# The down product of a mixture-of-experts step from rounded parts alone, and late experts' token lists from a table in DRAM

## The edit

All 256 hidden channels go through rounded parts, so the down product of half the columns is six rounded passes instead of one f32 product and three rounded passes. w2 is rounded whole, into one buffer instead of two. From the 13th expert on, no one-hot tile is made: 32 indirect DMAs put each token into a table in DRAM, which is read back once and transposed, and GpSimd copies each expert's column. The weights of the choices stand as 64 more columns behind each row of tokens in DRAM and are gathered with it. The diff, cut to its core:

```diff
-        hid_hi = [LS[:, 3072 + s * FC * P:3072 + s * FC * P + P] for s in range(2)]
-        dn_first_hi = [LS[:, 7168 + s * D:7168 + (s + 1) * D] for s in range(2)]
-        dn_first_lo = [TS[:, 6 * UPW + s * DNW:6 * UPW + s * DNW + D] for s in range(2)]
+        hid_hi = [LS[:, HID_AT + s * F:HID_AT + (s + 1) * F] for s in range(2)]
+        hid_lo = [LS[:, HID_LO_AT + s * F:HID_LO_AT + (s + 1) * F] for s in range(2)]
+        dn_hi_part = LS[:, 7168:7168 + DNW]
+        dn_lo_part = [TS[:, 6 * UPW + s * DNW:6 * UPW + (s + 1) * DNW] for s in range(2)]
...
+            eng.wait_ge(xg_zero, 1)
+            eng.wait_ge(wr_in, 32)
+            eng.dma_start(table.rearrange("(p n) a -> p (n a)", p=P), fill).then_inc(wr_in, 16)
             load_up(1, 1)
+            eng.wait_ge(weights, 1)
+            eng.dma_start(hf_rows.rearrange("(t p) n -> p t n", p=P)[:, :, D:XW], ww).then_inc(hf_stored[0], 16)
...
             def split_dn(e, s, extra=False):
                 w = 1 if extra else s % 2
                 eng.wait_ge(dn_in[w], landed(e, s, extra))
-                if extra:
+                if not isinstance(e, int) or e >= 1:
                     eng.wait_ge(dn_full, HALVES * e)
-                elif not isinstance(e, int) or e >= 2:
-                    eng.wait_ge(dn_full, HALVES * (e - 1))
-                act.activation(dn_first_hi[w], wdn[w][:, 0, :], ACT.Copy).then_inc(dn_hi, 1)
+                act.activation(dn_hi_part, WD[:, w, :], ACT.Copy).then_inc(dn_hi, 1)
 
             def hidden_evac(e, s):
                 eng.wait_ge(ht_full, e + 1)
                 if not isinstance(e, int) or e >= 2:
                     eng.wait_ge(dn_full, HALVES * (e - 1))
-                act.activation(hid_hi[s % 2], PS[:, 4, 0:P], ACT.Copy).then_inc(ht_evac, 1)
-                act.activation(hTe[:, s % 2, 1, :], PS[:, 4, P:2 * P], ACT.Copy).then_inc(ht_evac, 1)
+                act.activation(hid_hi[s % 2], PS[:, 4, 0:F], ACT.Copy).then_inc(ht_evac, 1)
 
             def down_evac(e, s):
                 if not isinstance(e, int) or e >= 2:
 
                     eng.wait_ge(scattered[s % 2], scatters_before(e, s))
-                eng.wait_ge(dest_done, 2 * e + 2)
+                eng.wait_ge(weight_done, e + 1)
...
+            def codes():
+
+                ch.mark(v.tensor_scalar(shift, cnt, float(P), float(P * (NE - 1)), ALU.mult, ALU.add))
+                ch.mark(v.tensor_scalar(first_code, slots[:, 0, 0:NE], float(P), 1.0, ALU.mult, ALU.add))
+                ch.mark(v.tensor_scalar(beyond, SL, P - 0.5, None, ALU.is_ge))
+                ch.sync()
+                ch.mark(v.scalar_tensor_tensor(out=shift, in0=slots[:, 0, 0:NE], scalar=-float(P), in1=shift, op0=ALU.mult, op1=ALU.add))
+                ch.link(v.tensor_tensor(code, SL, first_code.unsqueeze(1).to_broadcast([P, NT, NE]), ALU.add))
+                ch.link(v.tensor_tensor(beyond, beyond, shift.unsqueeze(1).to_broadcast([P, NT, NE]), ALU.mult))
+                ch.link(v.tensor_tensor(code, code, beyond, ALU.add))
+                ch.link(v.tensor_tensor(code, code, mk, ALU.mult))
+                for t in range(NT):
+                    ch.mark(v.max(code8[:, t, :], code[:, t, :]))
+                ch.sync()
+                v.tensor_scalar(codeu, code8.rearrange("p t k -> p (t k)"), -1.0, None, ALU.add).then_inc(codes_done, 1)
+
+            def table_columns():
+                eng.wait_ge(table_T, 1)
+                v.tensor_copy(tab, PS[:, 5, 0:2 * VEXP]).then_inc(table_done, 1)
...
-                eng.wait_ge(ht_evac, 2 * e + 2)
-                v.tensor_tensor(hid_lo[:, s % 2, :], PS[:, 4, 0:P], hid_hi[s % 2], ALU.subtract).then_inc(ht_lo, 1)
+                eng.wait_ge(ht_evac, e + 1)
+                v.tensor_tensor(hid_lo[s % 2], PS[:, 4, 0:F], hid_hi[s % 2], ALU.subtract).then_inc(ht_lo, 1)
 
             def split_dn_lo(e, s, extra=False):
                 w = 1 if extra else s % 2
                 eng.wait_ge(dn_hi, e + 1)
-                v.tensor_tensor(dn_first_lo[w], wdn[w][:, 0, :], dn_first_hi[w], ALU.subtract).then_inc(dn_lo, 1)
+                v.tensor_tensor(dn_lo_part[w], WD[:, w, :], dn_hi_part, ALU.subtract).then_inc(dn_lo, 1)
...
-            def turn(e, s, first=False, left=U + 1, listed=None):
-                if left > 4:
-                    if isinstance(e, int) and e + 4 >= NE:
-                        one_hot(e + 4, s, *listed[e + 4 - NE])
-                    else:
-                        one_hot(e + 4, s)
-                if left > 3:
+            def turn(e, s, first=False, left=U + 1):
+                early_step = isinstance(e, int) and e < FIRST
+                if early_step and e + 4 < FIRST:
+                    one_hot(e + 4, s)
+                if early_step and e + 3 < FIRST:
                     indices(e + 3, (s + 3) % U)
                 if left > 1:
                     x_lo(e + 1, (s + 1) % U)
+                if early_step and e == FIRST - 3:
+                    table_columns()
                 if not first:
                     hidden_low(e - 1, (s - 1) % U)
                 if left > 1:
                     split_up_lo(e + 1, (s + 1) % U, halves=(0,))
+                if first:
+                    codes()
                 if not first:
                     split_dn_lo(e - 1, (s - 1) % U)
                 if left == 1:
@@ -1594,38 +1633,31 @@
                 act_mul(e, s)
                 if left > 1:
                     split_up_lo(e + 1, (s + 1) % U, halves=(1,))
-                dest(e, s)
-
-            for s in range(U - 1):
-                turn(s, s, first=(s == 0))
+                if early_step:
+                    dest(e, s)
...
             def gather(e, s):
-                eng.wait_ge(ix_done, 2 * e + 2)
                 if not isinstance(e, int) or e >= 2:
                     eng.wait_ge(tx_full, HALVES * (e - 1))
+                    eng.wait_ge(weight_done, e - 1)
+                if isinstance(e, int) and e < FIRST:
+                    eng.wait_ge(ix_done, 2 * e + 2)
+                else:
+                    eng.wait_ge(table_done, 1)
+                    g.tensor_copy(ixg[:, s % 2:s % 2 + 1], tab[:, bass.ds(e, 1)]).then_inc(ix_done, 1)
+                    eng.wait_ge(ix_done, FIRST + 1 + e)
                 eng.sem_inc(pool_ready, 1)
                 g.indirect_dma_start(xg[:, s % 2, :], None, hf_rows,
                                      bass.IndirectOffsetOnAxis(ap=ixg[:, s % 2:s % 2 + 1], axis=0),
                                      bounds_check=T - 1, oob_is_err=False).then_inc(gathered[s % 2], 16)
 
+            def weight(e, s, expert=None, extra=False):
+
+                eng.wait_ge(gathered[s % 2], 16 * (e // 2 + 1) if isinstance(e, int) else (e - s) * 8 + 16 * (s // 2 + 1))
+                if extra:
+                    eng.wait_ge(y_evac0, e - 1)
+                    eng.wait_ge(y_evac1, e - 1)
+                elif not isinstance(e, int) or e >= U:
+                    eng.wait_ge(y_evac0, e - (U - 1))
+                    eng.wait_ge(y_evac1, e - (U - 1))
+                g.tensor_copy(wgt[:, s:s + 1], xg[:, s % 2, bass.ds(D + (e if expert is None else expert), 1)]).then_inc(weight_done, 1)
+                if not isinstance(e, int) or e >= FIRST:
+                    eng.wait_ge(scattered[s % 2], scatters_before(e, s) - (0 if extra else 16))
+                    g.tensor_copy(ixd[:, s:s + 1], tab[:, bass.ds(e + VEXP, 1)]).then_inc(dest_done, 1)
+
             def scatter(e, s):
+                eng.wait_ge(dest_done, e + 1)
...
+            def table_rows(n):
+                t, k = divmod(n, TOPK)
+                eng.sem_inc(pool_ready, 1)
+                g.indirect_dma_start(table, bass.IndirectOffsetOnAxis(ap=codeu[:, n:n + 1], axis=0),
+                                     rowd[:, t, k, :], None,
+                                     bounds_check=VEXP * P - 1, oob_is_err=False).then_inc(table_in, 16)
+
+            eng.wait_ge(xg_zero, 2)
             for r in range(2):
-                eng.wait_ge(hf_stored[r], 16 * NT // 2)
+                eng.wait_ge(hf_stored[r], 16 * NT // 2 + 16 * (1 - r))
             gather(0, 0)
             gather(1, 1)
+            weight(0, 0)
             gather(2, 2)
-
-            def turn(e, s, first=False, left=U):
+            weight(1, 1)
+
+            def turn(e, s, first=False, left=U, listed=None):
                 if left > 3:
                     gather(e + 3, (s + 3) % U)
+                if left > 2:
+                    weight(e + 2, (s + 2) % U, listed[e + 2 - NE] if isinstance(e, int) and e + 2 >= NE else None)
                 if not first:
                     scatter(e - 1, (s - 1) % U)
 
-            for s in range(U):
-                turn(s, s, first=(s == 0))
-            with eng.Fori(1, NE // U - 1) as i:
+            ROWS = 6
+            for e in range(FIRST):
+                turn(e, e % U, first=(e == 0))
+                if e == 1:
+                    eng.wait_ge(codes_done, 1)
```

(151 more changed lines are left out.)

120 lines of the change are left out of this document (64 added, 56 removed).

## What the kernel has to compute

```python
order = jnp.argsort(e_flat)                      # (token, choice) pairs by expert
row_token = jnp.zeros((P,), jnp.int32).at[dest].set(t_sorted)
xbuf = hf[row_token].reshape(nblk, M, D)         # blocks of M = 128 tokens, D = 1024

def expert_block(args):
    xb, e = args
    return (jax.nn.silu(xb @ w1[e]) * (xb @ w3[e])) @ w2[e]   # 1024 -> 256 -> 1024

ybuf = lax.map(expert_block, (xbuf, blk_expert)).reshape(P, D)
y_routed = jax.ops.segment_sum(ybuf[dest] * w_sorted[:, None], t_sorted, num_segments=T)
```

## Where the time went without the edit

| | |
|---|---|
| time, median of 3 | 1072.31 us (1071.15 to 1074.74) |
| profiled execution | 1068.97 us, its span 1067.4 us |
| PE / DVE / ACT busy | 93% / 78% / 64% of the span |
| stretch 640 to 720 us: PE, DVE, ACT busy | 79.81, 67.69, 61.04 of 80 us |
| the same stretch: granted clock, DMA share, GB/s | 1.00, 0.92, 356 |
| stretch 880 to 960 us: DMA share, GB/s | 0.97, 384 |
| chain of waits: loads of w2 for every other step start at | 627.11, 647.58, 667.55, 687.33 us |

### Profiler output for the unedited kernel

How to read it: one execution, slowest core, us unless ns; L and a number is a source line. 1 busy time by engine, 2 the same in 40 slices (tenths; PEclk the granted TensorE clock), 3 DMA queues, 4 the chain that set the end, 5 groups by cost and what they waited for, 6 DMA issues and landing times.

```text
span 1067.4 us, 15388 instructions
## 1 busy us (share of the span) xinstructions
PE 996.9 (93%) x4634; PEld 750.4 (70%) x4635; DVE 830.9 (78%) x1376; ACT 686.6 (64%) x1011; POOL 153.5 (14%) x159
## 2 busy tenths in 40 slices
PE   5999786989988999999999999999999999988896
PEld 4887465877446777777777777777777777766475
DVE  6636889543868788888888888888888888876896
ACT  5323887312136777777777777877877877766546
POOL 1001110000011121221221221221221212211000
PEclk9999999789999999999999999999999999999999
DMA  6422011415037999999998989988998999997871
GB/s 197 165 80 79 22 58 40 197 39 211 7 139 290 352 359 373 378 367 372 381 356 356 364 350 358 362 349 352 344 352 351 347 360 373 391 388 300 348 304 79
DMA packets 69522, 290.61 MB, mean 272 GB/s; under 512 B 22384, under 2 KB 22896, under 8 KB 43376
## 3 DMA queue, kind: packets, MB, share of 16 engines
q1 hardware_dynamic: 50192, 255.54, 62.2%
q0 software_dynamic: 19008, 33.60, 8.3%
q10 hardware_dynamic: 288, 1.05, 0.4%
HBM read 286.97 MB, written 38.80 MB: 305 GB/s over the span
## 4 chain that ended last, share of the span: by engine, by line
PE 36%; DMA 28%; DVE 19%; ACT 9%; issue 5%; SPq 2%; DVEq 0%; ACTq 0%; POOLq 0%
DMA WD<-in_w_dram 24%; DVE ul L1449 6%; ACT uh L931 4%; PE PS L1834 4%; PE PS L1836 4%; PE PS L1835 4%; PE PS L2115 3%; DMA RU<-in_w_dram 3%; PE PS L2094 3%; PE PS L2092 3%; PE PS L2093 3%; SPq L614 2%; PE PS L2188 1%; PE PS L2079 1%; DVE mx L1258 1%
## 5 line engine op out<-in xcount | busy, mean ns | idle before, releaser
L1449 DVE TENSOR_TENSOR ul<-RU,uh 128x2048 fp32r<-128x2048 f32 x132 | 302.0, 2288 | 70.4 <-ACT uh L931 70.4
L931 ACT ACTIVATE uh<-RU 128x2048 fp32r<-128x2048 f32 x132 | 253.6, 1923 | 8.1 <-issue 7.6
L2092 PE MATMUL PS<-ul,xgh 128*128 128x512 f32 x528 | 212.4, 402 | 0.0
L2094 PE MATMUL PS<-uh,xgl 128*128 128x512 f32 x528 | 206.6, 391 | 0.0
L2093 PE MATMUL PS<-uh,xgh 128*128 128x512 f32 x528 | 205.3, 389 | 0.0
L980 ACT ACTIVATE WK<-PS,wgt 128x512 f32<-128x512 f32 x132 | 90.9, 688 | 112.9 <-PE PS L2121 112.9
L1762 POOL DMA_INDIRECT routed<-WK,ixd x66 | 66.8, 1012 | 512.0 <-ACT WK L980 287.7
L2115 PE MATMUL PS<-WD,WK 128*128 128x512 f32 x264 | 134.8, 592 | 3.8 <-issue 1.9
L2094 PEld LDWEIGHTS PS<-uh,xgl 128*128 128x128 f32 x528 | 99.1, 188 | 22.1
L2093 PEld LDWEIGHTS PS<-uh,xgh 128*128 128x128 f32 x528 | 99.4, 188 | 19.2
L2092 PEld LDWEIGHTS PS<-ul,xgh 128*128 128x128 f32 x528 | 99.9, 189 | 18.2
(11 more groups left out here) (293 smaller groups left out, 1625.8 us busy)
## 6 DMA issues: line engine op xcount, KB each, us to landing
RU<-in_w_dram SPq DMA_DIRECT2D x132, 1024.0 KB, 8.4
WD<-in_w_dram SPq DMA_DIRECT2D x66, 1024.0 KB, 12.9
TL<-routed SPq DMA_DIRECT2D x16, 1024.0 KB, 12.8
wraw<-in_w_in_dram SPq DMA_DIRECT2D x20, 512.0 KB, 5.5
wraw<-in_w_out_dram SPq DMA_DIRECT2D x8, 512.0 KB, 3.3
TL<-in_w_ple_gate_dram SPq DMA_DIRECT2D x2, 2048.0 KB, 10.9
h<-in_x_dram SPq DMA_DIRECT2D x4, 512.0 KB, 7.6
swu<-in_ws_dram SPq DMA_DIRECT2D x2, 1024.0 KB, 7.1
```

Of the source, the lines that this page charges most:

```text
L931: act.activation(up_half(uh[w][:, :], g), up_half(RU[:, w, :], g), ACT.Copy).then_inc(up_hi, 1)
L1449: v.tensor_tensor(up_half(ul[w][:, :], g), up_half(RU[:, w, :], g), up_half(uh[w][:, :], g), ALU.subtract).then_inc(up_lo, 1)
L2092: pe.matmul(up_bank(s % 2), xh, up_cols(ul[w][:, :], c), start=(c == 0), stop=False)
L2094: mm = pe.matmul(up_bank(s % 2), xl, up_cols(uh[w][:, :], c), start=False, stop=(c == KC - 1))
```

## Measured

New time over old: 1.063, so slower.

The kernel takes 1141.43 us (median of 4 runs, 1133.54 to 1147.73) against 1073.53 us before: the ratio is 1.063, with a 95% interval of 1.055 to 1.071. It is slower by 68 us. The profiled execution is the slowest of the four, 1147.73 us, its span 1146.0 us.

A forecast was written before the change was run, and what follows sets the result against it. The prediction took a ring through w2's low part to bound each step at about 10.6 us, 0.56 more than before. Over 64 steps that is 36 us, plus 1 for table and routing: 1109 us, range 1088 to 1126.

The forecast's parts named there:

- the ring in the loop: Per step, transposes through ScalarE, VectorE's low parts and waiting passes: about 10.6 us, with a new TensorE wait for w2's low part.
- The term for the token table: 32 small table writes and the weights' store ahead of the first gather, against shorter routing: 0 to 5 us, taken as 1.
- the loop's term: Steps of the loop 0.56 us longer than before, over 64 steps: 36 us.
- TensorE would save 0.46 us a step: Six rounded passes save about 0.36 us, dropped index sums some 0.1; TensorE's work alone gives 9.55 us, but w2's low parts decide.
- The extra ScalarE time would lie beside the ring: ScalarE's additional time in a step was held to run beside the ring, adding nothing to the step.
- DMA get slack: In the loop, DMA was claimed to gain slack; no size given.
- The other side, 1043 us: Strongest opposing case: ScalarE and VectorE get ahead, TensorE's 0.46 us a step counts in full, 1043 us; faster given 0.10.

## Looking back

### Why the prediction was wrong

The forecast was 1109 us (1088 to 1126), slower; measured were 1141.4 us. The direction and the ring in the loop were right. The term for the token table was mis-sized by 29 us, and that alone puts the time outside the range; the loop's term was a few us too small.

**The main cause.** With the down product changed alone, the kernel takes 1114.9 us, 40.4 us more than before, and a late step 10.76 us in place of 10.07. With the table and the weight columns alone it takes 1104.8 us, 30.3 us more; the first eight steps take 109.0 us in place of 84.1. With the down product alone and ScalarE's and VectorE's roundings of w2 cut back to half of its columns it takes 1067.3 us. So the larger part of the loss is the rounding of all of w2 ahead of the passes that need it, and the smaller one the token table, of which GpSimd's 32 writes by themselves cost 18 us.

**TensorE would save 0.46 us a step, and this would not show.** Right. Twelve passes of 0.23 us replaced two f32 products and six passes. With the down product alone and those roundings halved, the late step (one of the 52 behind the first eight) stayed at 10.07 us: ScalarE waited for w2 about once a step, and the loads of weights took TensorE's place. They were close to setting the pace before the change too, when ScalarE waited for w2 37 times between 480 and 960 us, for 29.0 us.

**The ring: transposes, ScalarE, VectorE's low parts, and the passes that need them.** Right, and right in size. Forecast was a step of 10.6 us with a new wait of TensorE; a turn whose w2 had landed in time takes 10.48 us (from 664.21 to 674.69), and TensorE waited 39.8 us for the low part between 480 and 960 us.

**The extra ScalarE time would lie beside the ring, and DMA get slack.** This is the first step that failed, and it cost little. DMA did get slack (0.88 of the time busy between 480 and 960 us, against 0.93 before), but not in every turn, and where w2 lands late the extra ScalarE time is not beside the ring. A late step is 10.84 us in the mean, not 10.48: 13 of 52 took 11.2 us or more, against 4 before. In 9 of the 13 w2 came late. The chain of such a turn is load, then 1.92 us of ScalarE, then 2.29 of VectorE, then the passes, where it was 1.07 and 1.22 us:

```profile
754.17 1.91 ACT L994 ACTIVATE LS<-WD 128x2048 fp32r<-128x2048 f32 x1 [1.75 <-DMA WD<-in_w_dram]
756.11 2.29 DVE L1502 TENSOR_TENSOR TS<-WD,LS 128x2048 fp32r<-128x2048 f32 x1 [1.37 <-ACT LS L994]
756.18 0.70 PE L2205 MATMUL PS<-LS 128*128 128x512 f32 x2 [0.93 <-issue]
```

The other 4 stand right behind such a turn, and TensorE's granted clock was at 1.2 GHz for a part of that stretch (0.85 in the mean from one rounding of w2 to the next). Why w2 came late stays open. Two rows of windows of the changed kernel, the last two numbers being the DMA share and GB/s and ahead of them the granted clock:

```profile
755.00:760.00 5.00, 2.96 (x10) 1.93 (x9) 3.89 (x3) 3.63 (x4) 2.77 (x2) 0.88 0.86 350
760.00:765.00 5.00, 5.00 (x24) 4.10 (x23) 2.56 (x4) 3.21 (x6) 2.13 (x3) 0.78 0.62 225
```

That the high part counts is shown by two runs: with only the low part of the whole change halved a late step was still 10.51 us, and TensorE waited 28.7 us ahead of its first pass instead; with both halved, and without the table, it was 10.07. In all, the down product cost 40.4 us where the forecast had 36 for the loop.

**The table and the routing, "0 to 5 us", taken as 1.** This is the step that put the time outside the range. It cost 30.3 us by itself. The prediction set the 32 writes off against the shorter routing and gave no reading of GpSimd's queue; over the span before, that engine was busy for only 14%. But the writes stand in the same queue as the gathers, and GpSimd issues them one behind another. The rows allowed a sum: a gather and a scatter take about 1.0 us each to issue on the page before, so eight such issues in a turn are over 8 us of a 10 us step, with nothing left for any delay. Measured, most of the 32 issues took 0.97 us and 0.30 between, ten took 1.9 to 3.0 us, and one turn took 18.8 us; TensorE then stood for 11.4 us. With 32 such writes added to the kernel before it took 1091.2 us, 18 more. The other 12 us belong to the rest of the table part (copies of the weights, wider rows, the read-back, SyncE's wait) and were not told apart. With the writes spread over eight turns in place of six, the whole change took 9 us less, which is not clear of noise.

How long an issue took went with what VectorE did as it began. The ten writes that began under one of VectorE's subtractions of weights of 2048 columns, with both inputs in SBUF, took 1.89 to 2.96 us, and the other 22 took 0.97 to 1.00. In the turn of 18.8 us the writes at 404.38, 407.65 and 409.85 began under these:

```profile
404.21 2.29 DVE L1486 TENSOR_TENSOR ul<-RU,uh 128x2048 fp32r<-128x2048 f32 x1 [0.86 <-ACT uh L963]
406.42 2.28 DVE L1502 TENSOR_TENSOR TS<-WD,LS 128x2048 fp32r<-128x2048 f32 x1
408.95 2.28 DVE L1486 TENSOR_TENSOR ul<-RU,uh 128x2048 fp32r<-128x2048 f32 x1
```

The copy of an expert's weights at 413.45, with VectorE idle, took 0.20 us, and the one at 396.19, under such a subtraction, 1.32. The Trainium skill says in GPSIMD Engine Reference, 1. Specifications, that GpSimd shares its SBUF interfaces with VectorE and contends with VectorE instructions that have two SBUF inputs. By that rule the trace agrees. No run took the subtractions away, so what they cost in all stays open.

**The other side, 1043 us, with TensorE's saving in full.** No run came near it: with the longer roundings and the table out of the way the kernel takes 1067.3 us, held by the loads.

### What to carry to other kernels

Where three engines hand work round once in a step, add up the ring with the new lengths, and then again with the load at its latest, since a longer rounding stands behind every late load. When a transfer is added to an engine's queue, count its issue time for one turn against the step, however idle the engine is over the span. A table of 4096 entries written as 32 indirect transfers costs GpSimd about 41 us of issue at 1.27 us each, and took 54 us here (44.3 of issue, 9.8 between), so it is worth trying to begin it early or to spread it thin. The Trainium skill, DMA: Bandwidth & Descriptors, Rules for kernel authors, advises to coalesce many small transfers into a large one; no run here tried that.

### What the runs showed of the hardware that was not expected

- Two short waits of TensorE in one turn, 0.93 us at 756.18 and 1.11 us at 758.46, were followed by a lower clock. The granted clock was 0.88 and 0.78 of full in two stretches of 5 us, that is, a part of them was at 1.2 GHz and the rest at 2.4. Other turns in which w2 came late kept the full clock. Pairs of passes then started 0.85 us apart (759.20, 760.05, 760.91) and not 0.46, which lengthens the step behind:

```profile
758.46 0.94 PE L2213 MATMUL PS<-TS,LS 128*128 128x512 f32 x2 [1.11 <-DVE TS L1502]
759.20 1.05 PE L2205 MATMUL PS<-LS 128*128 128x512 f32 x2
760.05 1.05 PE L2209 MATMUL PS<-LS 128*128 128x512 f32 x2
760.91 1.05 PE L2213 MATMUL PS<-TS,LS 128*128 128x512 f32 x2
```

- A write of 128 x 8 bytes is as dear to issue as a gather of 128 rows (0.98 us median, 1.06), and landed 5.2 to 10.1 us later.
- A gather takes about as long to land when the engines are idle. The one that GpSimd issued at 412.39 us landed by 422.27, with TensorE, VectorE and ScalarE idle meanwhile and the DMA engines busy for 0.91 of the time between 412 and 420 us. Between 440 and 1000 us gathers landed 7.1 to 13.6 us after their issue, with 9.9 us as the median. What the writes moved was the issue, not the time from issue to landing.
